# Attention scores as keys by queries, in units of half the queries, in a hybrid Hyena, attention and mixture-of-experts layer

**Trace summary.** The page is one execution under the profiler, slowest core; times in us unless marked ns, Lnnn a source line. Parts: engine busy times, 40 slices in busy tenths (PEclk is TensorE's granted clock), DMA queues, the critical chain, the costliest instruction groups (busy, mean ns, idle before and its releaser), DMA issues.

```text
span 2443.1 us, 28201 instructions
## 1 busy us (share of the span) xinstructions
PE 2300.2 (94%) x10814; PEld 1787.4 (73%) x10814; DVE 1791.4 (73%) x1545; ACT 1502.7 (62%) x1512; POOL 327.3 (13%) x205
## 2 busy tenths in 40 slices
PE   7998998979998957999999999999999999999998
PEld 4367884556665746888888888888888888888886
DVE  5256445365554458889889889898898898898895
ACT  2165210256664434768768768768778778777774
POOL 0037002146561000000000000000000000000000
PEclk9999999989999978999999999999999999999999
DMA  7864104010001356999999999999999999999994
GB/s 251 314 203 117 56 26 170 9 37 1 0 1 52 129 220 239 354 366 392 368 368 397 359 372 397 366 364 397 366 366 396 364 367 393 366 375 388 365 371 139
DMA packets 216954, 646.16 MB, mean 264 GB/s; under 512 B 17369, under 2 KB 46557, under 8 KB 216195
## 3 DMA queue, kind: packets, MB, share of 16 engines
q1 hardware_dynamic: 210058, 622.86, 68.6%
q0 software_dynamic: 5888, 20.97, 3.1%
q10 hardware_dynamic: 888, 0.70, 0.1%
HBM read 615.12 MB, written 20.97 MB: 260 GB/s over the span
## 4 chain that ended last, share of the span: by engine, by line
PE 66%; issue 14%; POOL 6%; DVE 5%; ACT 5%; POOLq 2%; DMA 1%; DVEq 0%; ACTq 0%; SPq 0%
PE psum L311 19%; PE psum L313 19%; PE psum L312 19%; POOL prob L789 5%; PE psum L225 3%; ACT hring L1487 2%; DVE lring L1954 1%; PE psum L1158 1%; ACT xf L1467 1%; PE psum L236 1%; DVE hidT_lo L1974 1%; POOL rtmp L758 1%; ACT hidT_hi L1499 1%; POOLq L751 1%; POOLq L760 1%
## 5 line engine op out<-in xcount | busy, mean ns | idle before, releaser
L1954 DVE TENSOR_TENSOR lring<-wring,hring 128x2048 fp32r<-128x2048 f32 (+1 forms) x544 | 1143.8, 2130 | 164.1 <-ACT hring L1487 162.3
L1487 ACT ACTIVATE hring<-wring 128x2048 fp32r<-128x2048 f32 (+1 forms) x544 | 967.9, 1792 | 320.9 <-PE psum L313 304.0
L311 PE MATMUL psum<-hring,xe_hi 128*128 128x512 f32 (+1 forms) x1408 | 548.0, 389 | 3.3 <-ACT xf L1467 3.3
L313 PE MATMUL psum<-hring,xe_lo 128*128 128x512 f32 (+1 forms) x1408 | 542.9, 386 | 0.0
L312 PE MATMUL psum<-lring,xe_hi 128*128 128x512 f32 (+1 forms) x1408 | 542.0, 385 | 0.0
L311 PEld LDWEIGHTS psum<-hring,xe_hi 128*128 128x128 f32 x1408 | 264.4, 188 | 55.3 <-issue 3.7
L313 PEld LDWEIGHTS psum<-hring,xe_lo 128*128 128x128 f32 x1408 | 264.2, 188 | 51.8
L312 PEld LDWEIGHTS psum<-lring,xe_hi 128*128 128x128 f32 x1408 | 264.5, 188 | 49.0
L311 PE MATMUL psum<-hring,hidT_hi 128*128 128x512 f32 x672 | 263.4, 392 | 5.3 <-DVE hidT_lo L1974 5.3
L313 PE MATMUL psum<-hring,hidT_lo 128*128 128x512 f32 x672 | 261.6, 389 | 0.0
L312 PE MATMUL psum<-lring,hidT_hi 128*128 128x512 f32 x672 | 261.5, 389 | 0.0
(11 more groups left out here) (302 smaller groups left out, 2798.5 us busy)
## 6 DMA issues: line engine op xcount, KB each, us to landing
wring<-in_w_down SPq DMA_DIRECT2D x160, 1024.0 KB, 7.5
wring<-in_w_gate SPq DMA_DIRECT2D x128, 1024.0 KB, 9.1
wring<-in_w_up SPq DMA_DIRECT2D x128, 1024.0 KB, 9.0
wring<-in_w_gate SPq DMA_DIRECT2D x128, 352.0 KB, 4.0
wring<-in_w_up SPq DMA_DIRECT2D x128, 352.0 KB, 5.7
wmod<-in_w_mod SPq DMA_DIRECT2D x24, 1024.0 KB, 7.1
wring<-in_w_down SPq DMA_DIRECT2D x16, 512.0 KB, 7.8
wh<-in_w_in SPq DMA_DIRECT2D x12, 512.0 KB, 4.0
```

The costliest lines, as they stand in the source:

```text
L311: pe.matmul(ps, hi, w_hi, start=first, stop=False)
L313: return pe.matmul(ps, lo, w_hi, start=False, stop=last)
L1487: last = act.activation(hring[u % RH][:, 0:c], wring[u % RW][:, 0:c], ACT.Copy)
L1954: last = v.tensor_tensor(l[:, 0:c], w[:, 0:c], hi[:, 0:c].bitcast(fp32), ALU.subtract)
```

**Old kernel.**

| what | us |
|---|---|
| time, median of 3 (lowest, highest) | 2446.52 (2445.75, 2451.37) |
| the profiled execution: its own time / span in the trace | 2444.95 / 2443.1 |
| TensorE busy in the span | 2300.2 (94%) |
| VectorE / ScalarE / GpSimd busy | 1791.4 / 1502.7 / 327.3 |
| last inverse transform of the convolution ends on TensorE | 496.9 |
| first scores start | 503.01 |
| first exponential starts | 510.90 |
| last burst of value products starts | 757.12 |
| first output projection product starts | 770.44 |
| TensorE idle before the first forward transform of the third stage | 6.13 |

**Computes.**

```python
q = apply_axial_rope(rms_norm((hx @ w_q).reshape(B, S, N_Q_HEADS, HEAD_DIM), q_norm_g[l]), cos, sin)
k = apply_axial_rope(rms_norm((hx @ w_k).reshape(B, S, N_KV_HEADS, HEAD_DIM), k_norm_g[l]), cos, sin)
v = (hx @ w_v).reshape(B, S, N_KV_HEADS, HEAD_DIM)
attn_x = latent_attention(q, k, v, kc, vc)
...
def attend(q, k_all, v_all):
    s = jnp.einsum("bqgrd,bkgd->bgrqk", q, k_all, preferred_element_type=F32) * (HEAD_DIM ** -0.5)
    p = jax.nn.softmax(s, axis=-1).astype(v_all.dtype)
    return jnp.einsum("bgrqk,bkgd->bqgrd", p, v_all)
...
hy_x = hyena_mixer(hx @ w_h, kern_x, conv_w[l], conv_b[l], hyena_bias[l])
mix_x = jnp.concatenate([attn_x, hy_x], axis=-1) @ w_out[l]
x = x + g1 * mix_x
hx2 = modulate(rms_norm(x, norm2_g[l]), sh2, sc2)
x = x + g2 * expert_choice_ffn(hx2, w_router[l], w_gate[l], w_up[l], w_down[l])
```

**Modification.** Attention is cut into 8 units, each a pair of heads with one half (512) of the queries. Per unit the scores are computed twice. First with queries on the partitions, high part of the keys alone, only to get the row maxima (one unit ahead). Then with keys on the partitions ("turned"), 128 keys by 512 queries of one head at a time: the high part, and the low part together with four extra contraction rows that subtract the maximum of each query. ScalarE's exponential then writes the probabilities already turned, in a ring of four, and the value products follow one key tile behind. GpSimd adds the probabilities of the ten key tiles; two products with ones give the denominators, and VectorE divides the unit's output by them, the reciprocals in four pieces of 128 columns. The maxima of the first unit are found ahead of the loop. The last Hyena channel group's mixing on VectorE runs between the maxima of unit 0. The splits of the first output weights, and the first tile of the mixed rows, move into the last two units; the division of the last unit follows the first output tile. In the last channel group of the input projections the transposes of the gated product come after the first half of the third product, and VectorE's first sums of them before its end. The loops over units and over output tiles are written out. The core of the diff:

```diff
--- before.py
+++ after.py
...
+    qs = at("qs", [P, 2, 2, TT // 2, 2, HD], 139, fp32r)
+    qT = [at(f"qT{i}", [P, 2, 512], 147 + 4 * i, fp32r) for i in range(3)]
+    qm = [at(f"qm{i}", [P, 2, 512], kb, fp32r) for i, kb in enumerate((159, 163, 210))]
+    PR = 4
+    probT = at("probT", [P, PR, 2, 512], 182)
+    acc = at("acc", [P, 2, 2, 512], 198)
+    blk = at("blk", [P, 4, P], 206)
+    rden = at("rden", [P, 512], 208)
+    nmax = at("nmax", [P, 2, 2, 4], 222)
+    names3 = """kshi_ok kslo_ok kT_ps kT_ok kone_ok qshi_ok qslo_ok qT_ps qT_ok s_ps mx_ok nm_ps nm_ok
+        st_ps ex_ok pv_ps den_ps sum_ok mix_ok blk_in""".split()
     S.update({n: sem(n) for n in names3})
-    STEPS = 16
...
+                    if n == 4 and isinstance(c, int) and c == HC - 1:
+                        gated_transposes(c)
+            if not (isinstance(c, int) and c == HC - 1):
+                gated_transposes(c)
+        def gated_transposes(c):
             pe.wait_ge(S["u_ok"], c + 1)
             pe.wait_ge(S["uT_ok"], c + 1)
...
+        for u in range(NU):
+            if u >= 2:
+                pool.wait_ge(S["den_ps"], u - 1)
+            for kt in range(1, KT):
+                for hh in (0, 1):
+                    pool.wait_ge(S["ex_ok"], tile_of(u, kt, hh) + 1)
+                    total, now = acc[:, u % 2, hh, :], probT[:, (u * KT + kt) % PR, hh, :]
+                    so_far = probT[:, u * KT % PR, hh, :] if kt == 1 else total
+                    last = pool.tensor_tensor(total, so_far, now, ALU.add)
+                last.then_inc(S["sum_ok"], 1)
+                pool.drain()
...
+                if c == HC - 1 and k2 == 2:
+                    pe.wait_ge(S["z_ok"], HC - 1)
+                    for q in range(4):
+                        query_transposes(q // 2, q % 2, bank[q])
...
-        def scores(s, j, a, z):
-            half, hh, qt = s // 8, s // 4 % 2, s % 4
-            ps = bank[3 * (s % 2) + j][:, 0:(z - a) * P]
-            q = qT[:, hh, (4 * half + qt) * P:(4 * half + qt + 1) * P]
-            pe.matmul(ps, q, kT_hi[:, hh, a * P:z * P], start=True, stop=False)
-            return pe.matmul(ps, q, kT_lo[:, hh, a * P:z * P], start=False, stop=True)
...
+        def scores(u, s, first):
+            hh, qt = s // 4, s % 4
+            if s % 4 == 0:
+                pe.wait_ge(S["qT_ok"], 2 * u + hh + 1)
+            for ps, (a, z) in zip(range(first, first + 3), THIRDS):
+                last = pe.matmul(bank[ps][:, 0:(z - a) * P], qT[u % 3][:, hh, qt * P:(qt + 1) * P],
+                                 kT_hi[:, hh, a * P:z * P], start=True, stop=True)
+            last.then_inc(S["s_ps"], 1)
+        def maxima_rows(u, hh):
+            pe.wait_ge(S["mx_ok"], 8 * u + 4 * hh + 4)
+            need(pe, "nm_ok", 2 * u + hh)
+            need(pe, "mix_ok", u - 1)
+            pe.wait_ge(S["qT_ok"], min(2 * u + 4, 2 * NU))
+            pe.matmul(bank[7][HD:HD + 4, 0:P], nmax[:, u % 2, hh, :], ident[:, :], start=True, stop=True
+                      ).then_inc(S["nm_ps"], 1)
+        def turned_scores(u, kt, hh):
+            n = tile_of(u, kt, hh)
+            if kt == 0:
+                pe.wait_ge(S["nm_ok"], 2 * u + hh + 1)
+            need(pe, "ex_ok", n - 1)
+            ks = slice(kt * P, (kt + 1) * P)
+            pe.matmul(bank[3 + hh][:, :], kT_hi[:, hh, ks], qT[u % 3][:, hh, :], start=True, stop=False)
+            pe.matmul(bank[3 + hh][:, :], kT_lo[0:KROWS, hh, ks], qm[u % 3][0:KROWS, hh, :], start=False, stop=True
+                      ).then_inc(S["st_ps"], 1)
+        def values(u, kt):
+            if kt == 0:
+                need(pe, "mix_ok", u - 1)
+                pe.wait_ge(S["qT_ok"], min(2 * u + 4, 2 * NU))
+            for hh in (0, 1):
+                pe.wait_ge(S["ex_ok"], tile_of(u, kt, hh) + 1)
+                last = pe.matmul(bank[5 + u % 2][hh * HD:(hh + 1) * HD, :], v_all[:, kt, hh * HD:(hh + 1) * HD],
+                                 probT[:, (u * KT + kt) % PR, hh, :], start=(kt == 0), stop=(kt == KT - 1))
+            last.then_inc(S["pv_ps"], 1)
+        def denominators(u):
+            pe.wait_ge(S["sum_ok"], (u + 1) * (KT - 1))
+            need(pe, "nm_ok", min(2 * u + 4, 2 * NU))
+            need(pe, "mix_ok", u)
+            for hh in (0, 1):
+                last = pe.matmul(bank[7][hh * HD:(hh + 1) * HD, :], ones[:, 0:HD], acc[:, u % 2, hh, :], start=True, stop=True)
+            last.then_inc(S["den_ps"], 1)
+        pe.wait_ge(S["kone_ok"], 1)
+        pe.wait_ge(S["qT_ok"], 4)
+        for s in range(8):
+            if s == 1:
+                pe.wait_ge(S["z_ok"], HC)
+            need(pe, "mx_ok", s - 1)
+            scores(0, s, 3 * (s % 2))
+            if s >= 1:
+                for _ in range(5):
+                    pe.matmul(bank[6][:, 0:P], ident[:, :], ident[:, :], start=True, stop=True)
+            if s == 5:
+                maxima_rows(0, 0)
+        maxima_rows(0, 1)
+        for u in range(NU):
+            ahead = u + 1 < NU
             for kt in range(KT):
                 for hh in (0, 1):
-                    last = pe.matmul(bank[V_BANK][hh * HD:(hh + 1) * HD, :], v_all[:, kt, hh * HD:(hh + 1) * HD],
-                                     probT[:, hh, kt, :], start=(kt == 0), stop=(kt == KT - 1))
...
-                transposes(0)
-                transposes(1)
-                if kind != "tail":
-                    pe.wait_ge(S["p_ok"], r * STEPS + s + 1)
-                    if s == 0 and kind != "first":
-                        copied(pe, r, kind, ROUNDS["mid"][14][-1][0] - RB)
-                    if s == 8:
-                        copied(pe, r, kind, ROUNDS[kind][5][-1][0])
-                    if s == V_SLOT[1] + 1 or (s == V_SLOT[0] + 1 and kind != "first"):
-                        pe.wait_ge(S["pve_ok"], r * 2 + (s > 8))
-                    scores(s, 0, *TROUND[0])
-                transposes(2)
-                if kind != "tail":
-                    scores(s, 1, *TROUND[1])
-                    scores(s, 2, *TROUND[2]).then_inc(S["s_ps"], 1)
-                transposes(3)
-                if s == V_SLOT[1] or (s == V_SLOT[0] and kind != "first"):
-                    copied(pe, r, kind, thirds_done(kind, s) - 1)
-                    copied(pe, r, kind, thirds_done(kind, s))
-                    if kind != "tail":
-                        pe.wait_ge(S["p_ok"], r * STEPS + (s + 2))
-                    values(r, s)
...
+                    turned_scores(u, kt, hh)
+                if ahead and kt < 8:
+                    pe.wait_ge(S["mx_ok"], 8 * (u + 1) + kt)
+                    scores(u + 1, kt, 0)
+                if kt > 0:
+                    values(u, kt - 1)
+                elif u > 0:
+                    values(u - 1, KT - 1)
+                if kt == 1 and u > 0:
+                    denominators(u - 1)
+                if kt == 5 and u + 2 < NU:
+                    query_transposes(u + 2, 0, bank[5 + (u + 1) % 2])
+                    query_transposes(u + 2, 1, bank[7])
+                if kt == 7 and ahead:
+                    maxima_rows(u + 1, 0)
+                if kt == 9 and ahead:
+                    maxima_rows(u + 1, 1)
+        values(NU - 1, KT - 1)
...
+            if i == 0:
+                denominators(NU - 1)
...
+            for kt in range(KT):
+                for hh in (0, 1):
+                    g = u * KT + kt
+                    act.wait_ge(S["st_ps"], tile_of(u, kt, hh) + 1)
+                    if g >= PR:
+                        act.wait_ge(S["pv_ps"], g - PR + 1)
+                        act.wait_ge(S["sum_ok"], summed(g - PR))
+                    act.activation(probT[:, g % PR, hh, :], bank[3 + hh][:, :], ACT.Exp).then_inc(S["ex_ok"], 1)
+                if kt == 6 and u + 2 < NU:
+                    queries_out(u + 2, 0, bank[5 + (u + 1) % 2])
+                    queries_out(u + 2, 1, bank[7])
+                if u >= 6 and kt in (2, 4, 6, 8) and (u, kt) != (7, 8):
+                    high_wo(4 * (u - 6) + kt // 2 - 1)
+                if u == NU - 1 and kt == 7:
+                    high_mix(0, 0)
+            if u + 3 < NU:
+                high_q(u + 3)
+        high_wo(DK - 1)
...
+        def maximum(u, s, first):
+            hh, qt = s // 4, s % 4
+            v.wait_ge(S["s_ps"], 8 * u + s + 1)
+            v.tensor_reduce(nmax[:, u % 2, hh, qt:qt + 1], psum[:, first * 512:first * 512 + KT * P], AX.X, ALU.max,
+                            negate=True).then_inc(S["mx_ok"], 1)
+        def query_rows(u, hh):
+            v.wait_ge(S["qT_ok"], 2 * u + hh + 1)
+            v.tensor_copy(qm[u % 3][0:HD, hh, :], qT[u % 3][0:HD, hh, :].bitcast(fp32))
+        def maximum_rows(u, hh):
+            v.wait_ge(S["nm_ps"], 2 * u + hh + 1)
+            v.tensor_tensor(qm[u % 3][HD:KROWS, hh, :].rearrange("p (a b) -> p a b", b=P),
+                            bank[7][HD:KROWS, 0:P].unsqueeze(1).to_broadcast([KROWS - HD, 4, P]), blk[HD:KROWS, :, :],
```

(150 more changed lines are left out.)

223 lines of the change are left out of this document (54 added, 169 removed).

**Outcome.** Run time went down by 0.56%.

| | before | after |
|---|---|---|
| time, median (lowest, highest), us | 2447.23 (2445.75, 2452.34) | 2435.08 (2434.42, 2439.29) |
| the profiled execution's span, us | 2443.1 | 2433.3 |
| TensorE busy, us | 2300.2 | 2305.8 |
| VectorE / ScalarE / GpSimd busy, us | 1791.4 / 1502.7 / 327.3 | 1822.0 / 1437.8 / 365.4 |

The ratio of the times is 0.9944, 95% interval 0.9933 to 0.9955: about 14 us faster by the ratio, 12 by the medians. The forecast was 2412 us.

A forecast was written before the change was run, and what follows sets the result against it. TensorE bounds attention; seven units end at 716 us, the last at 739, so output projection starts there, not at 770.44; with the other terms about 34 us less. Predicted 2412 us, 8 times in 10 between 2396 and 2432.

The forecast's parts named there:

- Attention is bound by TensorE: Attention before the change: in its second half TensorE is busy 108.09 of 117 us, no other engine over 76.
- together 26 us against 31: TensorE's work in one attention unit, summed from product distances: 26 us, against about 31 per eight steps before.
- the 95.5 us given for them: Attention before: the 640 transposes cost 95.5 of 246 us, which the new order removes.
- The unit of 28.5 us: One attention unit takes 28.5 us, including 2 us added for reciprocals between maxima and the wait for maxima rows.
- slots of 2.65 us: Attention slots with scores for the maxima take about 2.65 us each, limited by VectorE too.
- 2 us for stalls: Added to each attention unit for the reciprocals between maxima and the wait for the maxima rows: 2 us.
- The limit named for a slot: Next scores wait for VectorE's previous maximum: 1.49 us plus about 0.4 of latencies, beside 1.8 of other TensorE work.
- Unit 0 loses 4 us to the moved mixing: First attention unit: it loses 4 us to the mixing moved there.
- GpSimd binds the last unit: Last attention unit, without scores: GpSimd's 18 additions of 1.25 us, 22.5 us with little slack, set its time.
- the 4 us that the forecast gave to a first output tile without waits for weight splits: Output projection: its first tile runs without waiting for weight splits, saving some 4 us more.
- Gated transposes give 2 to 3 us: Before attention: issuing the gated transposes earlier gains 2 to 3 us out of an idle of 6.13.
- forecast 517: Start of attention: the last inverse transform ends near 499 us, the eight exposed maxima take until about 517.

**Why the prediction was wrong.**

The kernel is 12 us faster by the medians, and 34 were forecast. The main cause of the measured outcome: the new order costs TensorE as much as the old, 29.2 us against 29.4 for 512 queries of two heads (a unit now, a span of eight steps before), and TensorE bounds both. What is won, 15.1 us up to the first output product, is waiting time. Of six spans before, two had a stall of 2.56 us and TensorE at about half its clock for 3.3 to 3.5 us behind it (granted 0.52 and 0.56): they took 34.0 and 33.7 us, the others 29.4 to 30.6. The six middle units of the changed kernel are level at 29.6 to 30.0: 179.4 us instead of 188.4. Another 4.6 us come from the first scores, which no longer wait for a pair's query splits and transposes; the rest of the section, its start and its last unit together, gives 1.5 (79.0 us before, 77.5 after). This account is read from two traces: no run moved the query splits in the kernel before, so what that alone would have won isn't shown.

Below, a slot is TensorE's work for one key tile, ten of them in a unit, and a turn is a change from fp32r products (scores) to plain fp32 products (values) and back.

- Bound. "Attention is bound by TensorE" was right, before (busy 29.4 of 30.5 us in a span without the long stall) and after. With the values in one pass, one fp32r instruction for each product and not two, a unit fell from 29.9 to 27.1 us and the kernel by 18 us; with the score products for the maxima issued twice a unit grew by 3.9 us and the kernel by 24 us.
- The failed step: the sum of TensorE's work in one unit, "together 26 us against 31" for eight steps before. It was priced 3 us too low: 29.2 us measured. Turned scores at 0.23 us each gave 9.2 us and measured 11.1; values taken from a long burst gave 8.8 and measured 10.0. About 2.2 us of it lie in the turns, an estimate: a long burst of values needs one turn per eight steps, the new order one in each of ten slots, and with the values of two key tiles together TensorE was busy 1.1 us less in a unit, 0.22 for each of five turns saved. The other microsecond was not traced to a cause. The scores for the maxima (5.6) and the rest were priced right. The 31 us against it was elapsed time, an average over spans with stalls and without, and not work: the gain was taken to be work, and the work didn't shrink. Nor did the transposes cost the 95.5 us given for them, a busy time that overlaps that of the products behind them: by distances between starts they took 8.5 us in a span, about 68 in eight, and the turned scores that replace them take 11.1 us a unit.
- The unit of 28.5 us, made from slots of 2.65 us and 2 us for stalls, was 30.0. It is 29.2 us of work and 0.8 of waiting. The error of 1.5 us over six units is 9 us, the largest term of the miss. The limit named for a slot was the chain of scores, maximum, scores; a middle unit shows only one wait of 0.73 us for it, and a slot of 2.74 us is TensorE's own.
- "Unit 0 loses 4 us to the moved mixing" of the last Hyena channel group between the maxima of the first unit. That unit took 37.8 us, 7.8 above a middle unit, and 10.2 above the same unit with the mixing done beforehand; the kernel's time did not change with that, as the unit then started 8.7 us later. VectorE was busy 15 us longer for it and not the 7.2 that the mixing takes alone: the same steps go from 0.42 to as much as 1.49 us beside GpSimd's additions. TensorE's granted clock was 0.86 in this unit and 1.00 in the next. The Trainium skill, page GPSIMD Engine Reference, section Specifications, says that GpSimd shares its SBUF interfaces with VectorE, and that VectorE's instructions in a 2-port perf mode or with two SBUF inputs contend for them. By that rule, the trace agrees: a step with two SBUF inputs went from 0.42 to 1.49 us, while the row maximum, which reads PSUM, stayed at 1.49.
- "GpSimd binds the last unit" at about 23 us: the unit took 23.55, but it was TensorE's, busy 23.43 of it; that the number fits is luck. GpSimd's additions ran on to 762.6 us, 7 us past the unit, and this took the 4 us that the forecast gave to a first output tile without waits for weight splits: the last four weight splits waited for the additions and the tile stalled 2.8 us. With the additions of four key tiles of the last unit left out the stall was gone and the tile 3 us shorter. So instead of 4 us won, 1.4 were lost from the first output product to the first residual sum; of these 5 us the run accounts for 3, and no run tested the rest.
- "Gated transposes give 2 to 3 us", by coming earlier in the input projections: nothing measurable. With them put back the ratio was 0.9941 against 0.9944. The transform waited for its matrices from memory, 4.7 us with the earlier transposes and 5.8 with them put back.
- The start: first turned scores at 514.6, forecast 517, right within 2.4 us.

The misses add up: 9 (units), 5 (unit 0), 5 (first output tile), 2 to 3 (transposes), and 3.5 us of scatter in the experts, less 2.4 at the start, are about 23 us, the distance from 2412 to 2435. The terms overlap a little, and each is good to about 1 us.

**What to carry to other kernels.**

Before replacing transposes by a second product, add up both orders on the bounding engine by distances between starts in the slot that will really run, turns between kinds of product included, and not by the distance inside a long burst of one kind. Take the idle time out of the "before" figure first: here work for work was even, and most of what was won was stalls behind one small operation on VectorE. Ask of work moved to GpSimd what it does to VectorE beside it, here up to 1.49 us for an operation of 0.42, and whether its tail holds buffers that the next stage wants.

**What the runs showed of the hardware.**

- A VectorE operation with two SBUF inputs, 128 by 256, took 0.42 us with GpSimd idle and up to 1.49 us beside a GpSimd addition; in the kernel before, the pair of query splits (128 by 512) took 1.29 us with GpSimd idle and 3.40 beside its multiplication. A cast with one SBUF input, 64 by 512, went from 0.41 to as much as 1.51 us. GpSimd's own pair of additions went from 2.51 to 2.7 us in the first unit.
- A turn between fp32r products and plain fp32 products (two instructions each) costs TensorE about 0.22 us in the slots of the changed kernel. The Trainium skill, page TensorEngine Tiling (Array Packing), section Key Properties, says that changing the tiling mode drains TensorE. By that rule the one-pass values, which still write a 64-column shape between products of 128 columns, should keep the cost; their trace does not show it: the products stand 0.23 us apart on both sides (609.10, 609.56, 609.79). The measurement decides here: the cost went away with the plain fp32 operands. That run also moved the second head's output to the first 64 partitions; but in the kernel before, where transposes of plain fp32 operands, 128 columns wide, stand in front of a score product, the next start is 0.31 us behind it and not 0.23, too:

```profile
616.24 0.38 PE L1026 MATMUL psum<-ident,prob 128*128 128x128 f32 x2
616.38 0.48 PE L1003 MATMUL psum<-kT_hi,qT 128*128 128x512 f32 x1
616.69 0.39 PE L1004 MATMUL psum<-kT_lo,qT 128*128 128x512 f32 x1
```

- TensorE's granted clock was 0.52 and 0.56 for 3.3 to 3.5 us behind two of three idle times of 2.56 us, and 1.00 behind the third.
- A reciprocal on VectorE of 128 by 128 from PSUM took 0.88 us in the changed kernel (1.76 for two), so four pieces and the multiplication of 0.69 us cost about 4.2 us a unit.
- The granted clock in unit 0 was 0.86 in one trace of the changed kernel and 1.00 in the run with the short last sum, where the unit took 35.6 us and not 37.8: the same code in both, with TensorE busy 32.6 and 28.5 us.
